# An encoder layer on one core: one more buffer for expert weights, and the out projection's first two chunks moved between the steps of the last head

### What is the reference?

```python
mod = (silu(c) @ ada_w + ada_b)          # six vectors: sh1, sc1, g1, sh2, sc2, g2
hm = rms_norm(x, norm1_g) * (1 + sc1) + sh1
y = diff_attention(hm, w_in, w_out, ...)  # 8 heads; o = rms_norm(o, subln_g) * (1 - lam_init); y = o @ w_out
x = x + g1 * y
hf = rms_norm(x, norm2_g) * (1 + sc2) + sh2
# hierarchical_moe: top-1 of 4 groups, top-2 of the 8 experts in it,
# each expert: g, u = split(xb @ w_gu[e]); (silu(g) * u) @ w_d[e]
x = x + g2 * hierarchical_moe(hf, ...)
out = rms_norm(x, final_g)
```

### What was edited?

A buffer `held` of 2 MB takes the chunk (expert 1, chunk 2), which so leaves the ring; its load is issued right behind that of the out projection's chunk 5. The out projection's chunks 0 and 1 are cut along k: what needs only the first seven heads is issued between the steps of the last head, the last two k-tiles of both after it. The gate's spreading then follows at once and not behind a whole chunk, and the PSUM banks are dealt out anew.

```diff
-SPARE = ((0, 3), (1, 0), (1, 1))
+SPARE = ((0, 3), (1, 0), (1, 1), (1, 2))
...
+        held = sb("held", [P, CH])
...
+        OUT_BANK = (B_Q, B_K, B_AT, B_O, B_S, B_S + 1, B_AT, B_O)
+        GATE1_BANK = (B_V, B_S, B_S + 1, B_MOD)
...
                 if ch == 5:
-
+                    load_spare(sp, 3)
                     sp.wait_ge(o_done, HEADS)
                     sp.wait_ge(ada_used, 24 * ADA_CH)
                     sp.wait_ge(gate_spread, 4)
...
+            def out_part(ch, k0, k1):
+                n = QKV_CH + ch
+                for a in range(TT):
+                    for k in range(k0, k1):
+                        last = mm(psum[:, OUT_BANK[ch], VD * a:VD * (a + 1)], attn_t[:, k, P * a:P * (a + 1)],
+                                  slot16(n % RING)[:, k, :], start=k == 0 and a == 0, stop=k == KT - 1,
+                                  skip_group_check=True)
+                if k1 == KT:
+                    last.then_inc(w_used, 1)
...
+            done_k = 2 * (HEADS - 1)
+            pe.wait_ge(ot_copied, done_k - 2)
+            out_loaded(0)
+            out_part(0, 0, done_k - 2)
             transpose_probs(last_head)
+            out_part(0, done_k - 2, done_k)
             attend(last_head, 1)
+            out_loaded(1)
+            out_part(1, 0, 6)
             transpose_out(last_head)
-
+            out_part(1, 6, done_k)
             pe.wait_ge(ot_copied, 2 * HEADS)
+            out_part(0, done_k, KT)
+            out_part(1, done_k, KT)
...
-            for ch in range(OUT_CH):
-                n = QKV_CH + ch
-                pe.wait_ge(w_loaded[n % RING], 16 * (n // RING + 1))
-                if ch >= 4:
+            pe.wait_ge(diag_ready, 1)
+            pe.wait_ge(qkv_ready, QKV_CH)
+            sum_mod(23, 1)
+            for i, b in enumerate(GATE1_BANK):
+                if b == B_MOD:
+                    pe.wait_ge(mod_ready, 24)
+                spread_diag(i, b)
+            for ch in range(2, OUT_CH):
+                out_loaded(ch)
+                if ch >= 6:
                     pe.wait_ge(y_read, ch - 3)
...
+                out_part(ch, 0, KT)
+                if ch == 2:
                     pe.wait_ge(gate_ready, 4)
                     pe.wait_ge(router_loaded, 96)
...
+                    transpose_x1(0)
+                transpose_x1(ch - 1)
+                add_logits(ch - 2)
```

More of the change, by code:

```diff
@@ L259, in slot_free @@
             return read.get(last, last + 1)
-        spare_halves = ((o_items, ada_ring[:, 1, :]), (gate2, ada_ring[:, 3, :]), (region_a[:, 0:D], region_a[:, D:]))
+        spare_halves = ((o_items, ada_ring[:, 1, :]), (gate2, ada_ring[:, 3, :]), (region_a[:, 0:D], region_a[:, D:]),
+                        (held[:, 0:D], held[:, D:]))
         def load_spare(queue, i):
@@ L599, in spread_diag, with out_loaded @@
                    start=True, stop=True).then_inc(gate_spread, 1)
+            def out_part(ch, k0, k1):
[7 more added lines that the diff above has]
+                    last.then_inc(w_used, 1)
+            def out_loaded(ch):
+                n = QKV_CH + ch
+                pe.wait_ge(w_loaded[n % RING], 16 * (n // RING + 1))
+            done_k = 2 * (HEADS - 1)
+            pe.wait_ge(ot_copied, done_k - 2)
+            out_loaded(0)
+            out_part(0, 0, done_k - 2)
             transpose_probs(last_head)
+            out_part(0, done_k - 2, done_k)
             attend(last_head, 1)
+            out_loaded(1)
+            out_part(1, 0, 6)
             transpose_out(last_head)
+            out_part(1, 6, done_k)
             pe.wait_ge(ot_copied, 2 * HEADS)
+            out_part(0, done_k, KT)
+            out_part(1, done_k, KT)
             def transpose_x1(ch):
@@ L628, in add_logits @@
                 last.then_inc(logits_added, 1)
-            for ch in range(OUT_CH):
-                n = QKV_CH + ch
-                pe.wait_ge(w_loaded[n % RING], 16 * (n // RING + 1))
-                if ch >= 4:
-                    pe.wait_ge(y_read, ch - 3)
[L635 to L648, removed]
+            pe.wait_ge(diag_ready, 1)
[8 more added lines that the diff above has]
+                if ch >= 6:
+                    pe.wait_ge(y_read, ch - 3)
+                out_part(ch, 0, KT)
+                if ch == 2:
                     pe.wait_ge(gate_ready, 4)
@@ L859, in _ @@
             copy_out(HEADS - 1)
-            for n, b in enumerate((B_Q, B_K, B_V, B_MOD)):
+            for n, b in enumerate(GATE1_BANK):
                 keep_gate1(n, b)
@@ L1104, in _ @@
                     dve.wait_ge(x1_ready, ch)
-                v.tensor_tensor(y_tmp, psum[:, 3 + ch % 4, :].rearrange("p (a n) -> p a n", a=TT),
+                v.tensor_tensor(y_tmp, psum[:, OUT_BANK[ch], :].rearrange("p (a n) -> p a n", a=TT),
                                 gate1[:, cols].unsqueeze(1).to_broadcast([P, TT, VD]), ALU.mult).then_inc(y_read, 1)
```

### Where does the old version spend its time?

One profiled execution on the slowest core, in us unless ns is written; L12 is line 12 of the kernel. 1 busy time (PEld: TensorE's weight loads), 2 busy tenths in 40 slices (PEclk: granted clock), 3 DMA queues, 4 the chain that ended last, 5 costly groups with the idle time before them and its releaser, 6 DMA issues.

```text
span 1578.8 us, 20926 instructions
## 1 busy us (share of the span) xinstructions
PE 1173.8 (74%) x8440; PEld 759.5 (48%) x8440; DVE 626.3 (40%) x1110; ACT 150.0 (10%) x354; POOL 111.4 (7%) x143
## 2 busy tenths in 40 slices
PE   2298899999997998876757757757757757756755
PEld 2187788888885887523313213313323313313311
DVE  6476766665884101445313213213213213213213
ACT  3000312122212101020000000000000000000001
POOL 4232111111111000000000000000000000000000
PEclk9598999999998999897988887878888888888888
DMA  9997999989995634799999999999999999999995
GB/s 312 348 349 254 346 372 366 366 304 308 373 373 197 249 124 177 286 423 426 397 423 425 423 424 425 423 423 427 422 424 426 423 423 426 423 423 426 423 423 232
DMA packets 142584, 577.75 MB, mean 366 GB/s; under 512 B 10318, under 2 KB 75980, under 8 KB 101068
## 3 DMA queue, kind: packets, MB, share of 16 engines
q1 hardware_dynamic: 115644, 474.37, 75.5%
q0 software_dynamic: 26896, 102.77, 18.1%
HBM read 575.02 MB, written 2.10 MB: 366 GB/s over the span
## 4 chain that ended last, share of the span: by engine, by line
PE 50%; DMA 39%; DVE 6%; another core or an unknown queue 2%; ACT 1%; issue 1%; SPq 0%; DVEq 0%; ACTq 0%
DMA ring<-in_moe_w_gu_dram 23%; DMA ring<-in_moe_w_d_dram 11%; PE psum L522 11%; PE psum L703 7%; PE psum L637 7%; PE psum L532 5%; PE psum L679 5%; PE psum L732 4%; DMA ring<-in_da_w_in_dram 4%; PE psum L752 4%; DVE arena L973 2%; PE psum L563 2%; PE psum L503 1%; PE psum L455 1%
## 5 line engine op out<-in xcount | busy, mean ns | idle before, releaser
L703 PE MATMUL psum<-ring,ada_ring 128*32 128x256 f32 x4000 | 299.5, 450 | 172.1 <-DMA ring<-in_moe_w_gu_dram 172.1
L703 PEld LDWEIGHTS psum<-ring,ada_ring 128*32 128x32 f32 x4000 | 134.7, 121 | 331.1 <-DMA ring<-in_moe_w_gu_dram 223.8
L973 DVE SCALAR_TENSOR_TENSOR arena<-ada_ring,silu_c,arena 128x512 f32<-128x512 f32 x360 | 270.6, 752 | 27.8 <-DMA ada_ring<-in_ada_w_dram 16.3
L732 PE MATMUL psum<-ring,arena 128*32 128x512 f32 x1024 | 170.3, 811 | 32.1 <-ACT arena L900 16.6
L522 PE MATMUL psum<-region_b,ring 128*128 128x256 f32 x768 | 167.8, 379 | 0.0
L522 PEld LDWEIGHTS psum<-region_b,ring 128*128 128x128 f32 x768 | 145.0, 190 | 19.2
L1280 DVE TENSOR_TENSOR arena<-psum,arena 32x512 f32<-32x512 f32 x112 | 76.9, 687 | 194.7 <-PE psum L732 192.0
L1269 DVE TENSOR_SCALAR arena<-arena 128x128 f32<-128x128 f32 x32 | 7.3, 227 | 356.4 <-ACT arena L895 356.4
L400 POOL DMA_DIRECT2D ada_ring<-in_ada_w_dram x128 | 98.0, 768 | 369.9 <-DVE arena L973 362.6
L637 PE MATMUL psum<-ring,region_a 128*128 128x256 f32 x512 | 114.9, 386 | 0.9 <-ACT region_a L820 0.9
L732 PEld LDWEIGHTS psum<-ring,arena 128*32 128x32 f32 x1024 | 38.6, 135 | 140.4 <-issue 87.8
(11 more groups left out here) (200 smaller groups left out, 717.9 us busy)
## 6 DMA issues: line engine op xcount, KB each, us to landing
ring<-in_moe_w_gu_dram SPq DMA_DIRECT2D x125, 2048.0 KB, 26.0
ring<-in_moe_w_d_dram SPq DMA_DIRECT2D x64, 2048.0 KB, 25.6
ada_ring<-in_ada_w_dram POOLq DMA_DIRECT2D x64, 1024.0 KB, 9.8
ring<-in_da_w_in_dram SPq DMA_DIRECT2D x24, 2048.0 KB, 27.7
ada_ring<-in_ada_w_dram POOLq DMA_DIRECT2D x64, 512.0 KB, 9.7
ring<-in_da_w_out_dram SPq DMA_DIRECT2D x8, 2048.0 KB, 26.6
region_a<-in_x_dram SPq DMA_DIRECT2D x1, 2048.0 KB, 13.3
region_b<-in_x_dram POOLq DMA_DIRECT2D x1, 2048.0 KB, 8.1
```

The source lines that it names most:

```text
L703: last = mm(psum[32 * n:32 * n + 32, B_GU, 0:256].rearrange("p (a b) -> p a b", a=2), x_items[:, k, SLOTS * i:SLOTS * (i + 1)], w[:, :, n ...
L732: last = mm(psum[32 * n:32 * n + 32, B_D + i % 2, :], hid_t[:, k, :], w[:, kk, n, :], start=k == 0, stop=k == FT - 1)
L973: ins = v.scalar_tensor_tensor(out=acc[:, par, :], in0=w, scalar=silu_c[:, k:k + 1], in1=acc[:, par, :], op0=ALU.mult, op1=ALU.add)
```

### How long did it take before?

| | before |
|---|---|
| median of the timed runs | 1578.09 us |
| the profiled execution: its own time / its span | 1580.5 us / 1578.8 us |
| TensorE busy (mean granted clock 0.882) | 1173.8 us, 74% |
| VectorE busy | 626.3 us, 40% |
| ScalarE busy | 150.0 us, 10% |
| read from memory, over the span | 575.02 MB, 366 GB/s |
| chain that ended last | PE 50%, DMA 39%, DVE 6% |

### Did it help?

New time over old: 0.9894, so faster.

With the change the kernel took 1562.85 us (median), the kernel before 1579.21 us on the same chip: ratio 0.9894, 95% interval 0.987 to 0.9919, which is 16.7 us faster (12.8 to 20.5). The profiled execution, 1559.68 us with a span of 1557.9 us, is the fastest of the four timed (1559.68 to 1565.35 us); beside the span before of 1578.8 us it saves 20.9 us. So the two traces show more than a usual execution gains, and the difference has to be explained as well.

What follows compares the result with a forecast made beforehand. It took TensorE's chain to bound the kernel up to the routing tables and the DMA from mid first expert group on. TensorE's 15 us plus the DMA's 5, less 1.5, gave 1559.5 us, range 1556 to 1566.

Steps and rivals of the forecast that it cites:

- Two bounds, one after the other: TensorE's chain bounds from last head to routing tables, the DMA from mid first expert group to the end; gains add to 20 us.
- TensorE's part: From the last head to the experts: filled idle time, a held clock and some tenths on transposes save 15 us.
- 10 us of idle time filled: Around the last head's scores, TensorE's pauses take about 10 us of products it must do anyway.
- 2.7 and 2.1 us from the clock: Kept busy, TensorE holds its clock: first out-projection chunk 2.7 us shorter, the attend's eight products 2.1 us shorter.
- The DMA's part: When the experts begin, one chunk of 2.1 MB less is left to load, 4.9 us at 424 GB/s.
- The 1.5 us taken off: Experts' first group: 1.5 us deducted, as VectorE is busy 17.5 of 20 us and weights come earlier than TensorE.
- The sign that was named: Experts' first group: weights 20 us earlier but TensorE only 15, so the ring may stay full a little longer.
- The way to no gain: Out projection: clock granted 0.84 for 1.00, eight chunks 2.7 us longer each, some 24 us in all, 1582 us; slower 0.02.

### Why was the prediction right?

The kernel became 16.7 us faster (interval 12.8 to 20.5), 17.5 us in a second timing, where 18.6 us had been forecast (1559.5 us; measured 1562.85). The main cause is that TensorE's chain through the last head and the out projection became shorter: with the reordering alone, and no further buffer, the kernel took 1565.31 us beside 1581.2, 15.2 us faster, and in that trace the stretch from the last head to the experts is 15.2 us shorter (143.1 against 158.3 us). The further buffer put alone into the kernel before gave 3.6 us (1577.35 us beside 1581.2).

Point by point:

- Two bounds, one after the other, so two gains that add. The two bounds are right; the adding is not proved. In eight traces the stretch up to the experts is shorter only where the order was changed (142.5 to 145.3 us, else 158.3 to 159.9), the experts' first group only where the buffer was added (98.6 to 99.4 us, else 102.5 and more), and behind the first group the rest lasted 838 to 841 us whatever was done. What ends the kernel there is the DMA at 424 GB/s, so time won by TensorE ahead of it is kept. But each gain measured alone makes 18.8 us together, the whole change 16.7 and 17.5 us, only 1.5 and 2.3 us more than the reordering alone; the intervals allow for a buffer that is worth its 3.6 us there as well as for one that is worth less.
- TensorE's part, 15 us: 10 us of idle time filled, 2.7 and 2.1 us from the clock. Measured from trace to trace, the stretch from the last head to the experts went from 158.3 to 142.5 us, 15.8 us; TensorE's idle time in it fell from 17.4 to 7.6 us, by 9.8 us, and its busy time for the same products from 140.9 to 134.9 us, by 5.9 us. The terms are borne out in their places: the last head's products with v went from 3.79 to 1.73 us, a chunk from 16.61 to 13.81 us, at a granted clock of 1.00, the 2.4 GHz level, where it had been 0.71 and 0.84. When useless products filled the pause and no work was moved, these were 1.99 and 14.08 us: the clock follows the pause, not the reordering. The Trainium skill says the same in "TensorE: Matmul & The Clock Gate" (What's actually happening): the array runs at 2.4 GHz while busy and is gated to 1.2 GHz when idle. This case's trace agrees: behind the pause, at 0.66 from 480 to 490 us, the products with v took 2.2 times as long.
- The DMA's part, 4.9 us for one chunk of 2.1 MB. The weights of the first group's last expert did come 4.8 us sooner with the buffer alone (710.19 against 715.01 us), but the kernel gained 3.6 us. At the group's end 3.5 us were left of it (736.21 against 739.71 us), since the hidden values of the group's last expert had to wait for the tables of ranks and weights that VectorE works out for the routing. The DMA shows the same loss from its side: at the turn to the second group, where the ring is full, it rested longer. From 720 to 780 us it moved 396 GB/s with the buffer and 408 before, which is 4.0 and 2.3 us of rest at 424. The term was oversized by some 1.3 us.
- The 1.5 us taken off, because VectorE's tables leave little room and TensorE comes only 15 us sooner. Right in direction and amount: it makes up for the oversized term, since 4.9 less 1.5 is 3.4 us, against 3.6 us measured. That the amounts meet so closely is partly luck, as the 1.5 us was an estimate without a working. The sign that was named, a ring that stays full longer, is there too wherever the buffer is: from 720 to 780 us the DMA moved 396 GB/s with the buffer alone and 408 before, and 414 and 406 GB/s in two profiles of the whole change against 421 with the reordering alone (1.4 and 2.5 us of rest against 0.4). The reason given fits as well: the weights gain some 5 us more than TensorE does, and that is as much with the buffer alone, where TensorE comes no sooner. VectorE's tables were 3.1 us late for the fourth expert in the first profile of the change and not late in the second. Where it could be tested they hold back about a microsecond: with the buffer alone and four of the six look-ups left out of which the tables are made, TensorE waited for the last down weights instead, the down products ended 1.2 us sooner after the experts' beginning (85.5 against 86.7 us), and the kernel was 4.0 us faster than before, not 3.6, which the intervals don't tell apart. With the whole change a cut of the tables gave 19.6 us over the kernel before; whether that is more than 16.7 or 17.5 us the intervals leave open.
- The way to no gain: that the granted clock falls once TensorE has no pause. It exists, but is far smaller. In three of five traces in which the pause was filled, the clock fell for some microseconds near 530 us and the stretch to the experts, where the work was moved, was 2 to 3 us longer (145.2 and 145.3 us against 142.5 and 143.1); in none of the three with the pause. Forecast was a clock of 0.84 through all eight chunks, 24 us. This is a part of why a usual execution gains less than the 20.9 us between the first two profiles: the first profile of the change had no such fall. The second profile, 7.6 us longer, lost 2.8 us of them in this stretch; 2.1 us lie before the last head, 0.4 us in the first group and 2.3 us behind it, and their cause stays open. Five traces against three are few, and the cause of the fall was not tried.

### What carries over to other kernels?

Look for work that needs only finished parts, and put it into the pauses of the critical engine; where that engine's clock falls in pauses, the products beside and behind the pause get shorter too, here 5.9 us on top of 9.8 us of idle time. Work that nobody needs does not serve for this: useless products in the same pauses, 14.2 us of them in about 8 us of pause, brought the clock back and delayed the steps behind them by as much. Ahead of a stretch that the DMA bounds, the date at which the consumer arrives counted in full here (15.2 us), even though the DMA had idle time before it, because the full ring isn't refilled until its first slot is read (before the change the DMA moved nothing from 637 to 645 us, the first 8 us of the experts). Bytes that lie in a further buffer by then count less than their length, here 3.6 of 4.9 us, since the ring is full for longer at the next turn. Executions of one kernel differed here by 7 us (1560.0 to 1567.3 us for the changed one), more than the buffer's whole term: take the gain from the timings, and its parts from several traces.

### What did the runs show of the hardware?

The granted clock fell to half, 1.2 GHz, while TensorE was busy without a pause: it was 0.50 from 530 to 535 us in the changed kernel with VectorE's tables cut short. In the second profile of the change the mean from 530 to 540 us was 0.66, and in the kernel whose pause was filled with useless products it was 0.66 from 530 to 535 us. Windows of the first of these:

```profile
530.00:535.00 5.00, 5.00 (x19) 4.36 (x18) 0.00 (x0) 2.89 (x10) 0.00 (x0) 0.50 1.10 348
535.00:540.00 5.00, 5.00 (x22) 4.31 (x21) 0.00 (x0) 0.00 (x0) 0.00 (x0) 0.91 1.05 413
```

The products themselves bear it out: the out projection's chunk there took 15.42, 16.00 and 14.64 us in place of 13.89, the small transposes and router products before it up to twice their time. In all three traces that have it, it came at the end of the products of 128x36 for the router's bias or right behind them, at the same point of the program; the other five traces have the same products at the same point and keep a clock of 1.00. In the two of them with the changed order TensorE even waited 0.2 us for ScalarE just behind these products. The Trainium skill's "TensorE: Matmul & The Clock Gate" (What's actually happening) ties the low level to idleness; no idle time shows here, so the measurement goes beyond that rule.

In the last stretch all eight traces show 424 GB/s between 780 and 1480 us, whatever had been changed ahead of it.
